# Conv norm by chunks with gate units in it, last-chunk taps on GpSimd, output projections by feature rows, cross attention between weight units

**Profiler page.** One profiled execution on the slowest core, in us unless ns is written; L12 is line 12 of the kernel. 1 busy time (PEld: TensorE's weight loads), 2 busy tenths in 40 slices (PEclk: granted clock), 3 DMA queues, 4 the chain that ended last, 5 costly groups with the idle time before them and its releaser, 6 DMA issues.

```text
span 1707.7 us, 31116 instructions
## 1 busy us (share of the span) xinstructions
PE 1610.8 (94%) x10930; PEld 1490.5 (87%) x10930; DVE 1177.6 (69%) x2394; ACT 823.7 (48%) x1439; POOL 290.1 (17%) x411
## 2 busy tenths in 40 slices
PE   7999999969889999998899999899999999999996
PEld 6899877758779999877899999899999988888885
DVE  3578588755446666575479999788888766566665
ACT  4533455444445444554446676533333444554552
POOL 1100133300000000000000000288888300000000
PEclk9999799989999999996799999999999999999998
DMA  7797111214336555451235565544444566555562
GB/s 246 217 210 199 63 63 62 63 62 148 99 104 209 183 183 180 140 166 45 87 117 169 172 196 178 165 138 135 138 145 136 162 195 194 189 194 196 188 194 98
DMA packets 70683, 257.24 MB, mean 151 GB/s; under 512 B 8240, under 2 KB 8448, under 8 KB 70352
## 3 DMA queue, kind: packets, MB, share of 16 engines
q1 hardware_dynamic: 67536, 245.92, 45.2%
q0 software_dynamic: 3072, 10.35, 2.8%
HBM read 253.62 MB, written 1.57 MB: 149 GB/s over the span
## 4 chain that ended last, share of the span: by engine, by line
PE 65%; issue 22%; DVE 6%; ACT 3%; DMA 2%; POOL 1%; DVEq 0%; SPq 0%; ACTq 0%; POOLq 0%
PE bank L334 16%; PE bank L335 16%; PE bank L336 16%; PE bank L768 3%; DMA ring_raw<-in_stream 2%; PE bank L373 2%; PE bank L374 2%; PE bank L375 2%; PE bank L389 1%; ACT arena L1006 1%; DVE arena L1355 1%; DVE arena L1383 1%; ACT ring_hi L889 1%; PE bank L559 1%; PE bank L449 1%
## 5 line engine op out<-in xcount | busy, mean ns | idle before, releaser
L1272 DVE TENSOR_TENSOR ring_lo<-ring_raw,ring_hi 128x1024 fp32r<-128x1024 f32 x467 | 573.1, 1230 | 253.1 <-ACT ring_hi L889 250.7
L334 PE MATMUL bank<-operand_hi,ring_hi 128*128 128x256 f32 x2272 | 660.0, 290 | 37.7 <-DVE operand_lo L1314 30.2
L335 PE MATMUL bank<-operand_lo,ring_hi 128*128 128x256 f32 x2272 | 649.6, 286 | 0.0
L336 PE MATMUL bank<-operand_hi,ring_lo 128*128 128x256 f32 x2272 | 649.2, 286 | 0.0
L889 ACT ACTIVATE ring_hi<-ring_raw 128x1024 fp32r<-128x1024 f32 x467 | 489.5, 1049 | 98.7 <-PE bank L336 44.7
L334 PEld LDWEIGHTS bank<-operand_hi,ring_hi 128*128 128x128 f32 x2272 | 443.1, 195 | 46.8 <-DVE ring_lo L1272 21.1
L335 PEld LDWEIGHTS bank<-operand_lo,ring_hi 128*128 128x128 f32 x2272 | 443.3, 195 | 0.1
L336 PEld LDWEIGHTS bank<-operand_hi,ring_lo 128*128 128x128 f32 x2272 | 442.6, 195 | 0.0
L874 POOL TENSOR_SCALAR onehots<-iota_k,routeT 128x128 f32<-128x128 f32 x256 | 207.0, 824 | 617.0 <-ACT routeT L1212 577.4
L789 PE MATMUL bank<-ring_hi,hidden_hi 128*128 128x512 f32 x512 | 199.2, 389 | 0.0
L790 PE MATMUL bank<-ring_lo,hidden_hi 128*128 128x512 f32 x512 | 199.2, 389 | 0.0
(11 more groups left out here) (273 smaller groups left out, 1892.5 us busy)
## 6 DMA issues: line engine op xcount, KB each, us to landing
ring_raw<-in_stream SPq DMA_DIRECT2D x467, 512.0 KB, 3.5
arena<-bias_rows POOLq DMA_DIRECT2D x8, 384.0 KB, 11.1
arena<-in_memT POOLq DMA_DIRECT2D x1, 1024.0 KB, 8.1
arena<-in_xT POOLq DMA_DIRECT2D x1, 1024.0 KB, 11.4
arena<-in_w POOLq DMA_DIRECT2D x2, 512.0 KB, 6.6
out_rows<-arena SPq DMA_DIRECT2D x2, 512.0 KB, 2.7
bias_rows<-arena POOLq DMA_DIRECT2D x1, 512.0 KB, 7.2
arena<-arena POOLq DMA_DIRECT2D x4, 128.0 KB, 4.4
```

Source lines behind the costliest of these rows:

```text
L334: pe.matmul(out, wh, xh, start=start, stop=False, **kw)
L335: pe.matmul(out, wh, xl, start=False, stop=False, **kw)
L336: return pe.matmul(out, wl, xh, start=False, stop=stop, **kw)
L1272: dve.tensor_tensor(w_lo[:, slot, :], raw[:, slot, :], w_hi[:, slot, :].bitcast(F32), ALU.subtract)\
```

**Old kernel.**

- median of three runs: 1714.26 us
- profiled execution, its own time: 1710.07 us
- span of that profile: 1707.7 us
- mean granted TensorE clock: 0.962
- TensorE matmul busy: 1610.8 us (94%)
- VectorE busy: 1177.6 us (69%)
- ScalarE busy: 823.7 us (48%)
- GpSimd busy: 290.1 us (17%)
- a tap on VectorE (L1355): 240 records, 515 ns each
- a unit's low part on VectorE (L1272): 467 records, 1230 ns each
- a unit's high part on ScalarE (L889): 467 records, 1049 ns each

**Computes.**

```python
h = rms_norm(x, norm_mix_g)
(u_conv, q, kc, vc, ks, vs, kw, vw, g_nsa_heads, g_conv, g_attn) = split(h @ w_in)
# depthwise convolution of width 31 over tokens, then a layer norm over the
# 1024 channels, SiLU, and a pointwise projection (conv_pw_w)
conv_out = conv_module(u_conv, conv_dw_w, conv_dw_b, conv_ln_g, conv_ln_b, conv_pw_w)
nsa_out = nsa_attention(...)                     # 16 heads: compressed + selected + window
y = sigmoid(g_conv) * conv_out + sigmoid(g_attn) * nsa_out
x = x + y @ w_out

h = rms_norm(x, norm_x_g)
q = (h @ wq).reshape(B, S, X_HEADS, X_HEAD_DIM)  # 4 heads of 256
s = einsum("bshd,bmhd->bhsm", q, k) / sqrt(X_HEAD_DIM)
p = softmax(s, axis=-1)
x = x + einsum("bhsm,bmhd->bshd", p, v).reshape(B, S, -1) @ wo

h = rms_norm(x, norm_ffn_g)
x = x + swiglu(h, ffn_in_w, ffn_out_w)
...                                              # second block, final norm
```

**Modification.**

- The 16 gate units no longer go one to a head: heads 3, 6, 9, 12 and 15 run without one, and gate units 11 to 15 follow after the loop, around the variance matmuls and ahead of `pw`.
- The 31 taps of channel chunk 7 are done by GpSimd, two per head, as a multiply and an add; VectorE does the other seven chunks, 38 of its taps ahead of the heads and then up to 7 instead of 9 per head. GpSimd also adds the eight chunks to one, so that the channel mean is one matmul instead of eight.
- Mean subtraction (VectorE) and squares (ScalarE, before VectorE) go chunk by chunk.
- The `wout` and `xo` projections take one unit per 128 input features (`rows_out`), summing all eight output chunks in banks 0 to 3; `pw` and `wout` units alternate after a start of three `pw` units. Residual, rounding and split follow by bank (`tail_operand`, `tail_rest`).
- The matmuls of the norms ahead of `xq` and ahead of the feed-forward go behind the first two units of those stages.
- Scores, transposes and values of the cross attention stand between `xq` and `xo` units.

```diff
+HEADS_ALONE = (3, 6, 9, 12, 15)
+GATE_UNITS = 16 - len(HEADS_ALONE)
+
+PWOUT = [(0, 0), (0, 1), (0, 2), (1, 0), (0, 3), (1, 1), (0, 4), (1, 2), (0, 5), (1, 3), (0, 6), (1, 4), (0, 7), (1, 5), (1, 6), (1, 7)]
...
 # TensorE
                 nsa_values(hh)
-                project_cols(U["gattn"] + hh, 5, ("gate", hh))
-
-            pe.wait_ge(taps, KC * CONV_W)
-            take(0, "cmean")
-            for c in range(KC):
-                m = pe.matmul(bank[0][:, 0:S], ones[:], cacc[:, c, :], start=c == 0, stop=c == KC - 1)
-            m.then_inc(conv_sum, 1)
-            pe.wait_ge(conv_cent, 1)
...
-            for k, name in ((O_CONV, "pw"), (O_Y, "wout")):
-                operand(k)
-                for n in range(8):
-                    project_cols(U[name] + n, 4 + cj % 4, (name, n))
-                    cj += 1
...
+                if gate_unit(hh) is not None:
+                    project_cols(U["gattn"] + gate_unit(hh), 5, ("gate", gate_unit(hh)))
+
+            pe.wait_ge(csum_done, 1)
+            drained(0, 1)
+            pe.matmul(bank[0][:, 0:S], ones[:], csum, start=True, stop=True).then_inc(conv_sum, 1)
+            for n in range(GATE_UNITS, 16):
+                if n == GATE_UNITS + 1:
+                    take(1, "cvar")
+                    for c in range(KC):
+                        pe.wait_ge(conv_sq, c + 1)
+                        m = pe.matmul(bank[1][:, 0:S], ones[:], hf[:, c, :], start=c == 0, stop=c == KC - 1)
+                    m.then_inc(conv_var, 1)
+                project_cols(U["gattn"] + n, (5, 6, 7, 4, 5)[n - GATE_UNITS], ("gate", n))
+
+            def rows_out(u, n, xh, xl, name, landed_bank):
+
+                unit(u)
+                if n == 0:
+                    for b in range(4):
+                        take(b, (name, b))
+                for c in range(KC):
+                    c0 = slice(c * P, (c + 1) * P)
+                    m = three(bank[c // 2][:, (c % 2) * S:(c % 2 + 1) * S], w_hi[:, u % RING, c0], w_lo[:, u % RING, c0],
+                              xh, xl, n == 0 and c % 2 == 0, n == KC - 1, skip_group_check=True)
+                    if n == KC - 1 and c in (1, 3, 5):
+                        m.then_inc(landed_bank, 1)
+                m.then_inc(unit_done, 1)
+
+            for kind, n in PWOUT:
+                u = pwout_unit(kind, n)
+                if kind == 0:
+                    project_cols(u, 4 + n % 4, ("pw", n), O_CONV if n == 0 else None)
+                else:
+                    pe.wait_ge(y_split, n + 1)
+                    rows_out(u, n, h_hi[:, n % 2, :], h_lo[:, n % 2, :], "wout", wout_bank)
...
+            x_query(0)
+            x_query(1)
+            norm(N_X)
+            x_query(2)
+            x_scores(0)
+            x_query(3)
+            x_query(4)
+            x_transposes(0)
+            x_scores(1)
+            x_query(5)
+            x_values(0)
+            x_query(6)
+            x_transposes(1)
+            x_scores(2)
+            x_query(7)
+            x_out(0)
+            x_values(1)
+            x_transposes(2)
+            x_scores(3)
+            x_out(1)
+            x_values(2)
+            x_out(2)
+            x_transposes(3)
+            x_out(3)
+            x_values(3)
+            for n in range(4, 8):
+                x_out(n)
...
 # GpSimd, for each head hh, behind the scaling of its probabilities
+                for k in range(2 * hh, min(2 * hh + 2, CONV_W)):
+                    v, w = vconv[:, 7, k:k + S], dw[:, 7, k:k + 1]
+                    if k == 0:
...
+                    else:
+                        pool.wait_ge(last_taps, k)
+                        pool.tensor_scalar(product[:, k % 2, :], v, w, 1.0, ALU.mult, ALU.mult).then_inc(last_product, 1)
+                        pool.wait_ge(last_product, k)
+                        pool.tensor_tensor(cacc[:, 7, :], cacc[:, 7, :], product[:, k % 2, :], ALU.add).then_inc(last_taps, 1)
+
+                for pair, after_head in enumerate((1, 2, 9)):
+                    if hh == after_head:
+                        pool.wait_ge(taps, 2 * CONV_W * (pair + 1))
...
+            pool.wait_ge(last_taps, CONV_W)
+            pool.wait_ge(csum_seq, 5)
+            pool.tensor_tensor(csum, csum, cacc[:, 7, :], ALU.add).then_inc(csum_seq, 1)
+            pool.wait_ge(taps, (KC - 1) * CONV_W)
+            pool.wait_ge(csum_seq, 6)
+            pool.tensor_tensor(csum, csum, cacc[:, 6, :], ALU.add).then_inc(csum_done, 1)
...
 # VectorE
+            some_taps(22)
             lo_to(U["gates"] + RING)
             some_taps(16)
             dve.wait_ge(bias_in, 16 * (P // SHIFTS))
             nsa_bias(0)
-            some_taps(2)
+            some_taps(18)
             lo_to(U["v"] + RING)
...
                 some_taps(2)
                 if hh + 2 < NH:
                     nsa_scale(hh + 2)
-                some_taps(7)
-            some_taps(KC * CONV_W)
+                some_taps(5)
+            some_taps((KC - 1) * CONV_W)
             nsa_out(KC - 1)
...
+            def add_bank(name, b, landed_bank, units):
+                if b < 3:
+                    dve.wait_ge(landed_bank, b + 1)
+                else:
+                    dve.wait_ge(unit_done, units)
+                v = xT[:, 2 * b:2 * b + 2, :].rearrange("p a b -> p (a b)")
+                dve.tensor_tensor(v, v, bank[b][:, :], ALU.add).then_inc(bank_free[b], 1)
...
+            def tail_rest(name, landed_bank, k, gain):
+
+                lo_to(FIRST_USE[k] + RING - 1)
+                add_bank(name, 0, landed_bank, FIRST_USE[k])
+                add_bank(name, 1, landed_bank, FIRST_USE[k])
+                rest_bank(name, 0, k, gain)
+                add_bank(name, 2, landed_bank, FIRST_USE[k])
+                rest_bank(name, 1, k, gain)
+                add_bank(name, 3, landed_bank, FIRST_USE[k])
+                rest_bank(name, 2, k, gain)
+                rest_bank(name, 3, k, gain)
```

More of the change, by code:

```diff
@@ L228, in build @@
         conv_cent = sem("conv_cent")
+        conv_sq = sem("conv_sq")
+        csum_done = sem("csum_done")
+        csum_seq = sem("csum_seq")
+        last_taps = sem("last_chunk_taps")
+        last_product = sem("last_chunk_product")
+        y_split = sem("y_split")
+        wout_bank = sem("wout_bank")
         conv_var = sem("conv_var")
@@ L284, in build, with gate_unit, pwout_unit @@
         uses, filled, base = [0] * 8, {}, {}
+        def gate_unit(hh):
+            return None if hh in HEADS_ALONE else hh - sum(a < hh for a in HEADS_ALONE)
+        def pwout_unit(kind, n):
+            return U["pwout"] + PWOUT.index((kind, n))
         def emptied(eng, name):
@@ L531, in x_scores, with x_query @@
+            for kind, n in PWOUT:
[5 more added lines that the diff above has]
+                    rows_out(u, n, h_hi[:, n % 2, :], h_lo[:, n % 2, :], "wout", wout_bank)
+            def x_query(n):
+                project_cols(U["xq"] + n, (4, 5, 0, 1, 4, 5, 4, 5)[n], ("xq", n), O_X if n == 0 else None)
             def x_scores(h):
-                take(h % 2, ("xs", h))
+                for k in range(2):
+                    emptied(pe, ("xq", 2 * h + k))
+                take(6, ("xs", h))
@@ L533, in x_scores, with x_transposes @@
                 for t in range(TT):
                     for k in range(2):
-                        m = pe.matmul(bank[h % 2][:, t * S:(t + 1) * S], qT[:, 2 * h + k, t * P:(t + 1) * P],
+                        m = pe.matmul(bank[6][:, t * S:(t + 1) * S], qT[:, 2 * h + k, t * P:(t + 1) * P],
                                       kx[:, 2 * h + k, :], start=k == 0, stop=k == 1)
                 m.then_inc(xs, 1)
[L539 to L544, removed]
+            def x_transposes(h):
@@ L560, in _, with x_out @@
                                       start=kt == 0, stop=kt == 1)
                     m.then_inc(xo_done, 1)
[L562 to L567, removed]
+            def x_out(n):
+                pe.wait_ge(xo_ready, max(n + 1, 2))
+                xh, xl = (h_hi, h_lo) if n < 2 else (a_hi, a_lo)
+                rows_out(U["xo"] + n, n, xh[:, n, :], xl[:, n, :], "xo", xo_bank)
@@ L602, in _ @@
             ffn_up(u0 + 1, (u0 + 1) % RING, 5, uses[5])
+            norm(N_FFN)
             for b in range(4):
@@ L1031, in _, with late_gate @@
                 act.activation(pcT[0:NCMP, s, :], bank[6 + s][0:NCMP, 0:S], ACT.Copy).then_inc(bank_free[6 + s], 1)
-                if hh:
-                    gate_copy(hh - 1)
-                hi_to(U["gattn"] + hh + RING)
+                if hh and gate_unit(hh - 1) is not None:
+                    gate_copy(gate_unit(hh - 1))
+                if gate_unit(hh) is not None:
+                    hi_to(U["gattn"] + gate_unit(hh) + RING)
                 if hh + 2 < NH:
                     nsa_exp(hh + 2)
[L1037 to L1040, removed]
+                if hh == NH - 2:
+                    emptied(act, ("gate", KC - 1))
```

(154 more changed lines are left out.)

78 lines of the change are left out of this document (47 added, 31 removed).

**Predicted.** TensorE was taken to set the pace, with its idle time and slow clock to be won. 13 + 2 + 5 + 10 - 8 - 1 = 21 us less than 1714.26 us, about 1693 us; predicted 1692 us, range 1673 to 1711.

**Outcome.** Change in run time: -1.4%.

The changed kernel took 1689.05 us (median of four runs, 1685.99 to 1692.33) against 1715.34 us before (four runs, 1704.25 to 1717.36). The ratio is 0.986, 95% interval 0.9814 to 0.9906: 1.4% or some 25 us faster. The profiled execution took 1692.33 us and has a span of 1689.8 us, 18 us under the span before.

The account below looks back on a forecast made before the run.

Parts of the forecast that it names:

- cross attention between weight units: Cross attention, 449 to 483 us: TensorE idle 13 us in 34; query and output units between its steps take back 10 us.
- the largest term, the head loop: Head loop: tightly packed on TensorE and VectorE; losing five gate units and some VectorE taps was to save 13 us.
- The projections interleaved: Between the two projections: interleaving hides about 4 us of TensorE's wait for VectorE's operand split, and 1 us of slow clock.
- The row-wise ends: Ends of the row-wise output projections: residual, rounding and split follow exposed, costing 4 us, twice, so 8 us.
- Conv norm: Conv norm, 344 to 368 us: stage stays about 22 us with five gate units moved in, a gain of 2 us.
- The rival: Head loop: GpSimd's taps stretch every head by 1.5 us (24 us), no loop gain, about 1718 us; slower had chance 0.09.
- The taps put ahead of the heads: Ahead of the head loop: the taps placed there were to cost 1 us.

**Why the forecast total held, and where its steps missed.**

The forecast was 1692 us (its own sum gave 1693); 1689.05 us were measured, with a ratio of 0.986 (0.9814 to 0.9906). The gain came mostly from putting the steps of the cross attention between weight units, which is worth 15 to 17 of the 26 us between the medians. The total held by luck: the largest term, the head loop, did not come, and larger gains elsewhere made up for it.

- **Main cause: cross attention between weight units; forecast 10 us, measured 15 to 17 us.** With the four heads put back behind one another, and their scores and transposes in two banks each as before, the kernel took 1705.59 us, 16.5 us more by medians (14.7 us by ratios). The forecast counted only TensorE's idle time in that stretch, 13 us, and took back ten. The stretch from first query to first feed-forward unit took 83.7 us in the kernel before, 68.7 us with the heads interleaved, and 86.9 us with them put back; 10.3 of these 18.2 us are idle time and 7.8 us are slower matmuls at a granted clock of 0.90 instead of 1.00. The forecast left out this clock.
- **The projections interleaved: forecast 5 us (4 us of waiting, 1 us of slow clock), less 4 us for the row-wise end; so 1 us better by forecast, 5.8 us as measured.** From first `pw` unit to first query unit (without the norm's 3.5 us, which moved) the kernel before took 54.7 us, the changed one 48.9 us. The wait was judged about right: TensorE's idle time fell only from 3.7 to 2.3 us, the first 1.5 us of the new tail included. The clock was not: TensorE was busy 51.0 us at a granted clock of 0.90 before and 46.6 us at 1.00 after, 4.5 us less for the same work, where 1 us had been set down. This is read from two profiles; no run put these projections back by themselves.
- **The row-wise ends, forecast 4 us each, were over-sized.** TensorE waited 1.5 + 0.4 + 0.4 us at each, 2.2 us by the unrounded times. The second and third wait lie between the first blocks of the next unit, so the splitting ran in part beside its matmuls. A wait of 2.2 us that was not forecast comes from the feed-forward's norm behind two units: the next unit waits for the square root, whose table load took 1.3 us:

```profile
491.24 1.28 ACT L1018 ACT_TABLE_LOAD   x1 [4.34 <-PE bank L412]
```

- **The step that failed: 13 us from the head loop.** The forecast had the loop give up what five gate units take. It went from 135.8 to 132.7 us, and the untouched loop took 133.1 us in the run that changed only the later part. So TensorE and VectorE both got relief (VectorE 113.7 to 83.0 us) and the loop stayed. The account, from the run with 24 matmuls that compute nothing in each of the five emptied heads (133.1 us at a clock of 0.99): 111.4 us of work are left, 8.6 us are slow matmuls, since the granted clock was 0.90, and idle time rose by 5.4 us, mostly waits for the scaling of the next head (3.8 to 7.6 us). A head without a unit still has to wait for bias, exponential, sums and scaling of the heads after it, and the unit had filled that wait. The chain of waits of the changed kernel shows one such passage (start and length), from the bias over the last exponentials and the sums to the scaling and the transposes; it takes 7.1 us, and TensorE stood idle for the last 1.1 us of it:

```profile
320.42 0.29 DVE arena L1537
323.32 1.27 ACT arena L1103 x7
324.61 0.18 DVE row_scale L1556
325.31 2.18 POOL arena L918 x6
327.53 1.54 PE bank L487 x6
```

- **That the loop's time follows the clock is shown.** The loop's unchanged instructions took 129.6, 132.7 and 138.9 us in three profiles with granted clocks of 0.95, 0.90 and 0.86; TensorE was busy 115.3, 120.0 and 124.7 us and idle 14.3, 12.7 and 14.2 us. By the same account as above, the five units taken out gained 3.5 us in the first of them and lost 5.8 us in the last. In the changed kernel's profile the clock fell to 1.2 GHz four times in the loop, at about 245, 272, 300 and 327 us: three times while TensorE stood idle for GpSimd's scaling, and at 300 us right behind a wait of 0.6 us for a copy on ScalarE. The longest single wait was 2.2 us. The Trainium skill, TensorE: Matmul & The Clock Gate, section "A second HAM failure mode: psum-queue depth-cycling", tells of a kernel whose short waits between groups of matmuls were frequent enough to make the clock swing between its two levels; the trace agrees, with waits of at most 2.2 us. What makes it fall in one profile and not in another stays open: before the wait's end at 273.24 us the changed kernel's clock fell, and in another profile of the same loop it stayed full through the same wait of 1.95 us.
- **Conv norm, forecast 2 us, measured 4.4 us.** The stage took 24.1 us before and 19.7 us after. With all gate units left in the loop it took 15.5 us: the norm by chunks, with one mean matmul, is worth 6.5 us against the old norm in the run that kept it (22.0 us), and the five units laid into it give 4.2 us back. Loop and norm together: 152.4 us with the units moved, 149.2 us with them in place, a difference that is smaller than what the loop varies by itself. No gain from moving the gate units is seen; the version with them in place took 1683.42 us, 5.6 us less, though its interval (0.9786 to 0.9855) overlaps that of the change.
- **The rival, GpSimd's taps stretching every head by 1.5 us, did not come true.** With the same taps and a unit in every head the loop took 133.7 us and the scaling was waited for 2.1 us. In the changed kernel a multiply and an add on GpSimd took 607 and 796 ns, 1.4 us for a tap against 0.5 us on VectorE, but in time that it had.
- **The taps put ahead of the heads cost nothing that shows.** With 38 taps more ahead of them, VectorE's busy time there rose from 21.2 to 36.3 us. From the first matmul of the compression to the loop the kernel before took 41.2 us (166.8 to 208.0), the changed one 39.5 us (170.8 to 210.3), where 1 us had been set down as a cost.

**What to carry to other kernels.**

Work that has no wait of its own (here a weight unit) pays well between the steps of a chain that has many (scores, softmax, transposes, values): in this kernel it saved 10.3 us of waits and, by a clock that stayed full, 7.8 us of slow matmuls. Taking such work out of a loop to fill a hole elsewhere can only move the hole, as it did here: first ask what each wait in the loop was covered by. When a stage's time does not follow its work, read busy, idle and granted clock apart before blaming an engine. And before reading a few microseconds out of one profile, see how far the same stage varies between profiles: this loop took 129.6 to 138.9 us with the same instructions.

**What the runs showed of the hardware.**

- 120 matmuls of 128x128 by 128x256 that computed nothing, 14.4 us of work, left a loop at 133.1 us, inside the 129.6 to 138.9 us that it took in three profiles without them. The granted clock of the loop was 0.99 with them and 0.86 to 0.95 without; the median of the whole kernel was 1687.01 us with them and 1689.05 us without.
- The granted clock fell to 0.90 over a loop in which no wait of TensorE was longer than 2.2 us (the changed kernel's profile).
- GpSimd's scaling got faster where VectorE had no taps to do. In the changed kernel VectorE's last tap starts at 300.9 us. The scaling's six instructions in the timeline of GpSimd (start, length, and idle time before them):

```profile
290.45 3.01 POOL L918 TENSOR_SCALAR arena<-arena,row_scale 128x128 f32<-128x128 f32 x6 [5.60 <-DVE row_scale L1559]
299.45 2.84 POOL L918 TENSOR_SCALAR arena<-arena,row_scale 128x128 f32<-128x128 f32 x6 [3.35 <-DVE row_scale L1559]
306.35 2.17 POOL L918 TENSOR_SCALAR arena<-arena,row_scale 128x128 f32<-128x128 f32 x6 [0.55 <-DVE row_scale L1559]
317.26 2.17 POOL L918 TENSOR_SCALAR arena<-arena,row_scale 128x128 f32<-128x128 f32 x6 [6.07 <-DVE row_scale L1559]
```

3.0 us fall to 2.17 us for the same work. In the run that left all taps on VectorE, up to the end of the loop, the same six instructions took 2.9 to 3.5 us each time, the last time at 328 us included. The Trainium skill, SBUF — State Buffer, section "Who interferes with whom", states that a VectorE instruction with two SBUF inputs, as a tap is, contends with a GpSimd instruction that reads SBUF; the trace agrees, with 3.0 against 2.17 us.
